# Attention of a transformer block: three score banks, one accumulator that VectorE copies out and inverts, and a shifted MLP order

### Which function is being tuned?

```python
# x (16, 2048, 1024) f32; 16 MLA heads, nope 64 + rope 32, value 64; D_FF 4096
def chunk_causal_attention(q, k, v):           # q, k (b, s, 16, 96), v (b, s, 16, 64)
    ...
    def one_block(args):
        qi, bi = args
        sc = jnp.einsum('bhqd,bkhd->bhqk', qi, k).astype(jnp.float32) * scale
        q_chunk = (bi * Q_BLOCK + jnp.arange(Q_BLOCK)) // CHUNK
        mask = key_chunk[None, :] <= q_chunk[:, None]
        sc = jnp.where(mask[None, None], sc, -jnp.inf)
        p = jax.nn.softmax(sc, axis=-1).astype(v.dtype)
        return jnp.einsum('bhqk,bkhd->bqhd', p, v)
...
    h = modulate(rms_norm(x, norm1_g[l]), shift1, scale1)
    proj = h @ w_in[l]
    ...
    y_a = gla_branch(...)                      # gated linear attention, 4 heads
    y_b = mla_branch(...)                      # calls chunk_causal_attention
    gates = jax.nn.sigmoid(merge_logits + b_merge[l])
    mixed = (gate_a * y_a + gate_b * y_b) @ w_out[l]
    x = x + gate1[:, None, :] * mixed
    h2 = modulate(rms_norm(x, norm2_g[l]), shift2, scale2)
    ff = jnp.square(jax.nn.relu(h2 @ mlp_w1[l])) @ mlp_w2[l]
    x = x + gate2[:, None, :] * ff
```

### What does the change do?

Scores get three banks and run three tiles ahead; the heads' accumulators share one bank. VectorE copies a finished accumulator to SBUF (`leave`), which frees the bank. In the first block of a sequence (j = 0) ScalarE still inverts the denominators by logarithm and exponential, now from the copy; from the second block on VectorE inverts them by a reciprocal. VectorE then multiplies in SBUF (`divide`), now also counted by a semaphore of its own. The order of ticks places F2's ticks earlier by half a tick and stretches A's, so that an F2 tick stands ahead of a head's first tile.

```diff
--- before.py
+++ after.py
@@ -30,6 +30,10 @@
 
 
 TICKS = {"RT": 1, "AD": 8, "NS": 5, "T": 4, "Wa": 12, "Wb": 18, "QG": 33, "Mg": 8, "WO": 8, "F1": 32, "F2": 64, "CV": 12}
+
+
+
+PHASE = {"A": (0.5, -1), "F2": (0.0, 0)}
 
 
 def ticks(stage, n):
@@ -72,7 +76,8 @@
         at = []
         for k, stream in enumerate(group):
             keys = [(s, n) for s, n in stream for _ in range(ticks(s, n))]
-            at += [((i + 0.5) / len(keys), k, i, key) for i, key in enumerate(keys)]
+            phase, length = PHASE.get(stream[0][0], (0.5, 0))
+            at += [((i + phase) / (len(keys) + length), k, i, key) for i, key in enumerate(keys)]
         seq += [key for _, _, _, key in sorted(at)]
     return seq
 
@@ -156,7 +161,7 @@
     + ["k_in%d" % i for i in range(3)] + ["v_in%d" % i for i in range(3)] + ["kr_in%d" % i for i in range(3)]
     + ["k_out%d" % i for i in range(4)] + ["v_out", "kr_out", "cs_out", "cs_in", "gate_in0", "gate_in1", "mk_out", "consts", "walpha", "pos", "x1_first",
        "rt_v", "rt_p", "rt_a", "prep_v", "prep_a", "prep_p", "ns_a", "ns_v", "ns_p", "w_a", "w_v", "w_p",
-       "q_a", "q_v", "q_p", "g_a", "g_v", "at_a", "at_t", "m_p", "o_p", "f1_p", "f2_t", "f2_p"]
+       "q_a", "q_v", "q_p", "g_a", "g_v", "at_a", "at_v", "at_t", "m_p", "o_p", "f1_p", "f2_t", "f2_p"]
     + ["cv_" + n for n in ("wukv", "win_m", "win_k", "win_v", "win_q", "win_g", "wuq", "win_ma", "win_mb",
                            "wgo", "wmo", "wout", "w1", "w2")]
 )
@@ -283,6 +288,7 @@
         kst = [big[:, 4096 + 512 * k:4096 + 512 * (k + 1)] for k in range(4)]
         qtm = [big[:, 3 * 2048 + 768 * k:3 * 2048 + 768 * (k + 1)].rearrange("p (h d) -> p h d", h=8) for k in range(4)]
         pts = [tmp[:, k // 2, 256 * (k % 2):256 * (k % 2) + 256].bitcast(BF16) for k in range(4)]
+        rden = lat_tm[0:64, :, :].rearrange("p a b -> p (a b)")[:, 0:2 * TB].bitcast(F32)
         ropeT = [tmp[:, 2 + k, 0:256].rearrange("p (h d) -> p h d", h=8) for k in range(2)]
         ropeU = [tmp[:, 2 + k, 256:512].rearrange("p (h d) -> p h d", h=8) for k in range(2)]
 
@@ -290,7 +296,7 @@
         PH = [p[:, :].bitcast(BF16) for p in PB]
 
 
-        rings = {"all": list(range(8)), "s": [4, 5], "o": [6, 7], "qg": [2, 3, 4, 5, 6, 7], "f1": [0, 1]}
+        rings = {"all": list(range(8)), "s": [4, 5, 6], "o": [7], "qg": [2, 3, 4, 5, 6, 7], "f1": [0, 1]}
         turn = {k: 0 for k in rings}
         uses = [0] * 8
         place = {}
@@ -794,11 +800,11 @@
                     ins = PE.matmul(PB[p][:, 0:w], lhsT=kbuf[g % 3][:, (k0 + kt) * 128:(k0 + kt + 1) * 128], rhs=qT[:, h, c0:TB], start=True, stop=True)
                     ins.then_inc(*fill(("s", n, h, kt)))
 
-                scores(*steps[0])
-                scores(*steps[1])
+                for s in range(3):
+                    scores(*steps[s])
                 for s, (h, kt) in enumerate(steps):
-                    if s + 2 < len(steps):
-                        scores(*steps[s + 2])
+                    if s + 3 < len(steps):
+                        scores(*steps[s + 3])
                     i = kt - j * NTT
                     c0 = 128 * i if i > 0 else 0
                     w = TB - c0
@@ -821,8 +827,7 @@
                     pe.wait_ge(*arrived(n, "wgo", c // 2))
                     feature_major(("ya", n, c), weights(n, "wgo", c // 2), 128 * (c % 2), ogT, "all")
                     pe.wait_ge(*arrived(n, "wmo", c // 2))
-                    pe.wait_ge(*freed(("O", n, 14)))
-                    pe.wait_ge(*freed(("O", n, 15)))
+                    pe.wait_ge(*at("at_v", (n, "O", 15)))
                     feature_major(("yb", n, c), weights(n, "wmo", c // 2), 128 * (c % 2), O, "all")
                     yield
 
@@ -1092,17 +1097,15 @@
                 NK = (j + 1) * NTT
                 steps = [(h, kt) for h in range(16) for kt in range(NK)]
 
-                def finish(h):
-                    o0 = 64 * (h % 2)
-                    ln = tmp[o0:o0 + 64, 2 + (h // 2) % 2, :]
-                    act.wait_ge(*full(("O", n, h)))
-                    if h >= 4:
-                        act.wait_ge(*freed(("O", n, h - 4)))
+                def invert(h):
+                    act.wait_ge(*freed(("O", n, h)))
+                    if h > 0:
+                        act.wait_ge(*at("at_v", (n, "O", h - 1)))
                     else:
-                        act.wait_ge(*at("q_p", (n, "rope", 7)))
-                    ACT.activation(out=ln, in_=PB[where(("O", n, h))][64:128, :], func=AF.Ln).then_inc(*up("at_a", (n, "ln", h)))
+                        act.wait_ge(*full(("lt", n, 1)))
+                    ACT.activation(out=rden, in_=tmp[64:128, 2 + h % 2, :], func=AF.Ln).then_inc(*up("at_a", (n, "ln", h)))
                     act.wait_ge(*at("at_a", (n, "ln", h)))
-                    ACT.activation(out=ln, in_=ln, func=AF.Exp, scale=-1.0).then_inc(*up("at_a", (n, "r", h)))
+                    ACT.activation(out=rden, in_=rden, func=AF.Exp, scale=-1.0).then_inc(*up("at_a", (n, "r", h)))
 
                 for s, (h, kt) in enumerate(steps):
                     i = kt - j * NTT
@@ -1115,10 +1118,11 @@
                         act.wait_ge(*at("q_v", (n, "sum", 23)))
                     act.wait_ge(*at("q_a", (n, "rsk")))
                     ACT.activation(out=pts[s % 4][:, 0:w], in_=PB[where(("s", n, h, kt))][:, 0:w], func=AF.Exp, scale=rsk[:, kt, h:h + 1]).then_inc(*free(("s", n, h, kt)))
-                    if kt == 1 and h > 0:
-                        finish(h - 1)
-                    yield
-                finish(15)
+                    if kt == 1 and h > 0 and j == 0:
+                        invert(h - 1)
+                    yield
+                if j == 0:
+                    invert(15)
                 yield
 
             def Mg(n):
@@ -1128,7 +1132,7 @@
                         if c >= 2:
                             act.wait_ge(*at("m_p", (n, c - 2)))
                         else:
-                            act.wait_ge(*freed(("O", n, 15)))
+                            act.wait_ge(*at("at_v", (n, "O", 15)))
                         ACT.activation(out=tmp[:, 2 * gi + c % 2, :], in_=PB[where(("gate", n, gi, c))][:, :], func=AF.Sigmoid, bias=cols[:, 16 + 8 * gi + c:17 + 8 * gi + c]).then_inc(*free(("gate", n, gi, c)))
                     yield
 
@@ -1420,19 +1424,43 @@
                 b, j = BLOCKS[n]
                 NK = (j + 1) * NTT
 
-                def finish(h):
+                def leave(h):
+
+                    if h == 0:
+                        dve.wait_ge(*at("q_p", (n, "rope", 7)))
+                    elif h > 1:
+                        dve.wait_ge(*at("at_v", (n, "O", h - 2)))
+                    dve.wait_ge(*full(("O", n, h)))
+                    DVE.tensor_copy(out=tmp[:, 2 + h % 2, :], in_=PB[where(("O", n, h))][:, :]).then_inc(*free(("O", n, h)))
+
+                def invert(h):
+                    dve.wait_ge(*freed(("O", n, h)))
+                    if h > 0:
+                        dve.wait_ge(*at("at_v", (n, "O", h - 1)))
+                    else:
+                        dve.wait_ge(*full(("lt", n, 1)))
+                    DVE.reciprocal(out=rden, in_=tmp[64:128, 2 + h % 2, :]).then_inc(*up("at_v", (n, "r", h)))
+
+                def divide(h):
                     o0 = 64 * (h % 2)
-                    dve.wait_ge(*at("at_a", (n, "r", h)))
+                    dve.wait_ge(*at("at_v", (n, "r", h)) if j > 0 else at("at_a", (n, "r", h)))
+                    dve.wait_ge(*freed(("O", n, h)))
                     if h == 0:
                         dve.wait_ge(*freed(("o", n, 3, 1)))
-                    DVE.tensor_tensor(out=O[o0:o0 + 64, h // 2, :], in0=PB[where(("O", n, h))][0:64, :], in1=tmp[o0:o0 + 64, 2 + (h // 2) % 2, :], op=ALU.mult).then_inc(*free(("O", n, h)))
+                    DVE.tensor_tensor(out=O[o0:o0 + 64, h // 2, :], in0=tmp[0:64, 2 + h % 2, :], in1=rden, op=ALU.mult).then_inc(*up("at_v", (n, "O", h)))
 
                 for h in range(16):
                     for kt in range(NK):
-                        if kt == 2 and h > 0:
-                            finish(h - 1)
+                        if kt == 2 and h > 0 and j == 0:
+                            divide(h - 1)
+                        if kt == NK - 1:
+                            leave(h)
+                            if j > 0:
+                                invert(h)
+                                divide(h)
                         yield
-                finish(15)
+                if j == 0:
+                    divide(15)
                 yield
 
             def Mg(n):
```

### Where does the old version spend its time?

One profiled execution on the slowest core, in us unless ns is written; L12 is line 12 of the kernel. 1 busy time (PEld: TensorE's weight loads), 2 busy tenths in 40 slices (PEclk: granted clock), 3 DMA queues, 4 the chain that ended last, 5 costly groups with the idle time before them and its releaser, 6 DMA issues.

```text
span 3600.2 us, 48406 instructions; the slowest of 8 cores (3576.8 to 3600.2 us)
## 1 busy us (share of the span) xinstructions
PE 2889.1 (80%) x13952; PEld 1269.4 (35%) x13952; DVE 978.5 (27%) x1782; ACT 1781.0 (49%) x3629; POOL 793.9 (22%) x956
## 2 busy tenths in 40 slices
PE   2466379568988789797798889898988789888888
PEld 0122134223443334432244434443443234432343
DVE  1224213421234112431023522432253113510110
ACT  0123334347246772477734652476257753577520
POOL 1002101420305012140021512231223011410132
PEclk8787679889999999899999999999999999999999
DMA  8978983974544345543354546453544354533544
GB/s 135 186 175 155 144 157 117 147 159 122 169 132 128 99 131 157 126 131 94 103 152 139 147 132 174 126 155 112 170 131 124 107 158 133 137 100 88 154 127 129
DMA packets 615618, 491.73 MB, mean 137 GB/s; under 512 B 131316, under 2 KB 564836, under 8 KB 614632
## 3 DMA queue, kind: packets, MB, share of 16 engines
q1 hardware_dynamic: 485008, 399.61, 40.0%
q0 software_dynamic: 21536, 67.25, 10.6%
q10 hardware_dynamic: 108824, 21.78, 3.2%
HBM read 485.77 MB, written 74.32 MB: 156 GB/s over the span
## 4 chain that ended last, share of the span: by engine, by line
PE 57%; ACT 11%; DMA 10%; issue 8%; POOL 4%; ACTq 4%; DVE 3%; SPq 1%; another core or an unknown queue 1%; DVEq 0%; POOLq 0%
PE ps_b L633 21%; PE ps_b L859 10%; ACT sb_tmp L1117 7%; PE ps_b L794 6%; PE ps_b L627 6%; PE ps_b L809 4%; PE ps_b L837 3%; DMA sb_actT<-w_ada 2%; DMA sb_slot<-win_s 2%; PE ps_b L593 2%; ACTq L1019 2%; DMA sb_slot<-w_s 2%; ACTq L1017 2%; DMA sb_big<-val_s 1%; DMA sb_slot<-wout_s 1%
## 5 line engine op out<-in xcount | busy, mean ns | idle before, releaser
L1117 ACT ACTIVATE sb_tmp<-ps_b,sb_rsk 128x512 bf16<-128x512 f32 (+3 forms) x1280 | 746.9, 621 | 297.6 <-PE ps_b L794 213.2
L633 PE MATMUL ps_b<-sb_hT,sb_slot 128*128 128x512 bf16 x3328 | 784.5, 386 | 136.2 <-ACT sb_tmp L1144 85.3
L794 PE MATMUL ps_b<-sb_qT,sb_big 100*128 100x512 bf16 (+3 forms) x1280 | 450.3, 358 | 242.4 <-ACT sb_tmp L1117 232.2
L859 PE MATMUL ps_b<-sb_slot,sb_actT 128*128 128x512 bf16 x2048 | 527.1, 385 | 4.6 <-DVE sb_tmp L1475 1.9
L633 PEld LDWEIGHTS ps_b<-sb_hT,sb_slot 128*128 128x128 bf16 x3328 | 317.7, 99 | 522.7 <-issue 184.6
L809 PE MATMUL ps_b<-sb_tmp,sb_big 128*128 128x512 bf16 (+3 forms) x1280 | 452.3, 360 | 41.8 <-DMA sb_big<-val_s 40.0
L1629 POOL TENSOR_TENSOR sb_actT<-sb_tmp 128x512 bf16<-128x512 f32 x256 | 265.2, 1039 | 653.2 <-ACT sb_tmp L1144 488.8
L627 PE MATMUL ps_b<-sb_slot,sb_hT 128*128 128x512 bf16 (+1 forms) x1536 | 348.5, 387 | 46.7 <-DMA sb_slot<-win_s 46.7
L1428 DVE TENSOR_TENSOR sb_R<-ps_b,sb_tmp 64x512 bf16<-64x512 f32 x128 | 87.4, 683 | 933.5 <-ACT sb_tmp L1105 933.4
L794 PEld LDWEIGHTS ps_b<-sb_qT,sb_big 100*128 100x128 bf16 x1280 | 126.1, 99 | 561.6 <-issue 495.7
L1643 POOL TENSOR_TENSOR sb_x<-sb_x,sb_tmp 128x512 f32<-128x512 f32 x64 | 80.8, 1267 | 913.3 <-DVE sb_tmp L1475 912.7
(11 more groups left out here) (155 smaller groups left out, 2877.2 us busy)
## 6 DMA issues: line engine op xcount, KB each, us to landing
sb_slot<-w_s SPq DMA_DIRECT2D x256, 512.0 KB, 5.2
sb_slot<-win_s SPq DMA_DIRECT2D x160, 512.0 KB, 5.1
sb_big<-val_s SPq DMA_DIRECT2D x56, 512.0 KB, 4.1
sb_actT<-w_ada SPq DMA_DIRECT2D x12, 2048.0 KB, 19.0
sb_R<-x SPq DMA_DIRECT2D x32, 512.0 KB, 5.8
w_s<-mlp_w POOLq DMA_DIRECT2D x16, 1024.0 KB, 22.2
sb_slot<-wgo_s SPq DMA_DIRECT2D x32, 512.0 KB, 5.7
sb_slot<-wmo_s SPq DMA_DIRECT2D x32, 512.0 KB, 5.8
```

Of the source, the lines that this page charges most:

```text
L633: ins = PE.matmul(PB[i][:, :], lhsT=wv[:, kc, c0:c0 + 128], rhs=src[:, kc, :], start=(kc == 0), stop=(kc == 7))
L794: ins = PE.matmul(PB[p][:, 0:w], lhsT=kbuf[g % 3][:, (k0 + kt) * 128:(k0 + kt + 1) * 128], rhs=qT[:, h, c0:TB], start=True, stop=True)
L859: ins = PE.matmul(PB[acc[tt]][:, :], lhsT=actT[:, f, tt * 128:(tt + 1) * 128], rhs=wv[:, i, :], start=(f == 0), stop=(f == 31))
L1117: ACT.activation(out=pts[s % 4][:, 0:w], in_=PB[where(("s", n, h, kt))][:, 0:w], func=AF.Exp, scale=rsk[:, kt, h:h + 1]).then_inc(*free((" ...
```

### What were the times without the change?

| quantity | value |
|---|---|
| time, median of 3 runs | 3619.79 us (3602.27 to 3643.31) |
| profiled execution | 3601.33 us, span 3600.2 us |
| spans of the 8 cores | 3576.8 to 3600.2 us, granted TensorE clock 0.924 to 0.930 |
| busy, TensorE (PE) matmul | 2889.1 us, 80% |
| busy, ScalarE (ACT) | 1781.0 us, 49% |
| busy, VectorE (DVE) | 978.5 us, 27% |
| busy, GpSimd (POOL) | 793.9 us, 22% |
| chain that ended last | PE 57%, ACT 11%, DMA 10%, issue 8% |

### What was predicted before the run?

In the six longer attention stages, ScalarE's exponentials and TensorE's scores wait for each other across two banks. 212 us less, 14 back, net about 195, of which 175 kept: 3619.8 - 175 = 3445 us, range 3380 to 3540.

### Faster or slower?

Run time went down by 3.9%.

The changed kernel takes 0.9611 of the time of the kernel before, 95% interval 0.9585 to 0.9636: 3.9% faster. On the 3619.79 us of before that is 3479 us (3619.79 x 0.9611). The profiled executions took 3601.33 us before and 3457.27 us after. Both kernels also have executions in which one half of the chip runs slower; the ratio leaves those out, so all comparisons here are of ratios and of profiled executions, not of medians.

What follows compares the result with a forecast made beforehand.

Steps and rivals of the forecast that it cites:

- 175 us forecast: Whole kernel: the gain kept from a net of about 195 us, since denser stages may meet loads or the clock.
- a third bank hides most of the short waits: Six longer attention stages: a third score bank holds one more exponential (0.685 us), hiding most idle spells behind MLP matmuls.
- the shifted MLP tick covers the copy: Before each next head's first product: the shifted 1.02 us MLP tick covers the single accumulator's copy, about 0.65 us.
- taking 117 us of inversion from ScalarE as a gain: Six longer stages: ScalarE loses a 0.59 us logarithm and 0.63 us exponential per head, 1.22 x 96 = 117 us.
- a reciprocal of up to 5 us hidden: VectorE, per head: a reciprocal up to about 5 us stays hidden if heads shrink from 7.9 to 7 us.
- the sizes by stage: Attention stages: second blocks 127 to about 112, third 185 to 143, last 225 to 176 us; first blocks about nothing.
- The forecast sum of 212 us for the six stages: Second, third and last blocks of both sequences: 2 x (15 + 42 + 49) = 212 us less.
- the 20 us that the forecast kept back: Whole kernel: of about 195 us net gain only 175 was kept, for denser stages may meet loads or the clock.
- what comes back behind the stages: Stage ends: the reciprocal stands before the merge, giving back 2 us x 7 = 14 us.
- Two sums of the forecast: Attention's share of the 3600 us span: eight stages 1175 us, the six with more than one block of keys 1079 us.
- the strongest way to slower: Six longer stages: a 12 us reciprocal makes heads last 13.4 us, 207 us more, 3827 us; chance of slower 0.06.

### Why was the prediction right in size and wrong in its parts?

The forecast was 3445 us, range 3380 to 3540, faster. Measured was a ratio of 0.9611 (0.9585 to 0.9636), 3479 us on the median before, so the direction held and the range held the time; of the 175 us forecast about 141 came.

**Main cause: the third score bank, with its copy hidden by the shifted order.** With two score banks and all other parts of the change kept, the kernel took 0.9897 of the time before: only 1.0% of the 3.9% was left. With three banks and the copy alone it took 0.9811, with the shifted order added 0.9654, and with the reciprocal added, which is the whole change, 0.9611. Before, TensorE waited 374 times for an exponential, 232.2 us in all. Most of these waits come from the two banks: during the four MLP matmuls (1.02 us) ScalarE ran through both ready banks and idled 0.61 us, and TensorE's score after the next two then needed a bank that ScalarE was only just reading, as here in the last stage:

```profile
3269.31 0.38 PE L794 MATMUL ps_b<-sb_qT,sb_big 100*128 100x512 bf16 x1 [0.33 <-ACT sb_tmp L1117]
```

With a third bank one more exponential (0.68 us) is in stock, and the waits fell to 129 (98.1 us) with three banks and the copy alone, and to 44 (106.6 us) in the changed kernel, where most of the rest comes from late sums of a norm: with the norm moved only 11.9 us remained. Two things were not run: the shifted order alone, and a third bank beside two accumulators, for which no bank is free.

**Right: a third bank hides most of the short waits.** The last stage of all has no norm beside it. Between its first and last exponential it took 220 us before and 161 us after; with two banks and the rest of the change kept it took 197 us, with three banks and ScalarE inverting 182 us. TensorE's waits for exponentials there fell from 39.0 to 0.5 us. So 36 of the 59 us go with the third bank, and 21 with the inversion's move; TensorE is then busy nearly all of the time (161.0 of 162.2 us).

**Right: the shifted MLP tick covers the copy.** The forecast said so with no price. With the old order alone restored the kernel took 0.9782, and TensorE waited 78.3 us for the copy, against 12.4 us. The copy was forecast at 0.65 us and took 0.69.

**Wrong: taking 117 us of inversion from ScalarE as a gain.** This term led the forecast. Those operations did leave ScalarE (its busy time in the second block's stage fell from 92.8 to 73.6 us), but with the inversion put back on ScalarE the kernel took 0.9654 instead of 0.9611. The inversion's move was worth 0.4%, hardly more than the intervals can tell from nothing. The term was not empty: without the move the eight stages took 35 us more. But that is far from 117 us, and about 22 us of it were paid back in the parts between the stages.

**Why it was worth so little, the step that was missing.** The forecast asked only whether VectorE's work for a head (4.7 us as measured) fits into a head's time, and called a reciprocal of up to 5 us hidden. It fits, but it was not hidden. The forecast did not ask what else stands in VectorE's and ScalarE's orders. During attention VectorE also sums the squares for the norm of the next block, and ScalarE takes the inverse root of that sum between two exponentials. A sum that finds the reciprocal (3.35 us) ahead of it comes late; ScalarE, which takes its instructions in order, stands still at a 0.29 us logarithm; the exponentials behind it are late, and TensorE stops. ScalarE's waits for these sums grew from 53.7 to 121.6 us, and with ScalarE inverting and the rest of the change kept they were 60.3 us: half of them go with the reciprocal. The other half has other causes, such as GpSimd's squares, which the sums add up and which come late behind GpSimd's additions for the MLP.

With the same operations, but the inverse root placed one norm tick behind its sum, the kernel took 0.937: a further 2.4% of the time before. TensorE's waits for exponentials fell from 106.6 to 11.9 us. In that arrangement the reciprocal is worth much: with it a profiled execution took 3358.78 us, with ScalarE inverting 3462.91 and another one 3443.84 us. These are single executions on different chips, and 31 us of the first difference lie behind the last stage, at a granted clock of 0.77 to 0.87 instead of 0.96; about 73 us are left (the last blocks' stages took 162 against 184 us). Whether the kernel before would also gain from the norm's move was not run.

**Wrong by this: the sizes by stage.** Second blocks were forecast to fall from 127 to about 112 us and stayed at 124 us; with the norm moved they took 111 and 107. Third blocks were forecast at 143 us and took 152; with the norm moved 132 and 131. Last blocks were forecast at 176 us and took 178 beside a norm and 161 without one: forecast 49 us less each, measured 50 and 59. The forecast sum of 212 us for the six stages came to 174 us. With the norm moved the same six fell by about 261 us (1065 to 804), more than the forecast. So the sizes by stage were too small for what banks and inversion can give, and the waits for the norm's sums were left out; these two errors, and the 20 us that the forecast kept back, partly cancel, and that the total came so near is in part luck.

**Too small: what comes back behind the stages.** The forecast took 2 us for each of seven stage ends, 14 us. The parts outside the stages took 28 us more, and about 22 of them go with the reciprocal: with ScalarE inverting, the six parts between the stages took 1452 us instead of 1474 (1447 before). One piece can be read: the last head's copy waits on VectorE behind MLP products, its reciprocal follows, and the merge's first product with attention's result waits:

```profile
918.14 0.68 DVE L1434 COPY sb_tmp<-ps_b 128x512 f32<-128x512 f32 x1
...
919.00 3.35 DVE L1442 RECIPROCAL sb_lat_tm<-sb_tmp 64x512 f32<-64x512 f32 x1 [0.17 <-DVE sb_tmp L1434]
...
922.45 0.69 DVE L1450 TENSOR_TENSOR sb_R<-sb_tmp,sb_lat_tm 64x512 bf16<-64x512 f32 x1
...
923.38 3.05 PE L639 MATMUL ps_b<-sb_R,sb_slot 128*128 128x512 bf16 x8 [4.42 <-DVE sb_R L1450]
```

The columns are start, length, engine, and the idle time before with who ended it; L1434 is the copy, L1442 the reciprocal, L1450 the multiply. That copy ended 5.4 us after the last value product (at 913.4 us), and the eight matmuls after the 4.42 us wait took 3.05 us instead of 1.89. With ScalarE inverting, TensorE ran the same matmuls without a wait. All such waits of TensorE for L1450 sum to 12.7 us. The rest of the 28 us was not separated.

**Two sums of the forecast were added wrongly.** It said that the eight attention stages take 1175 us and the six longer ones 1079. The windows of the trace add up to 1270 us (102 + 126 + 185 + 230 + 93 + 128 + 185 + 221) and 1075 us. No term of the forecast time hung on either; the second enters only the 3827 us of the strongest way to slower, which would be 4 us more.

**The strongest way to slower did not come.** It needed a reciprocal of 12 us; the chip took 3.35 us, within the 5 us that the forecast called hidden, though it was not hidden from the norm's sums. By the Trainium skill, page "VectorE: DVE Perf Modes", section "First, the fixed hardware budget", a reciprocal repeats its divide step eight times; no run here shows the steps one by one; it took 4.9 times the multiply of the same shape (3.35 against 0.68 us).

### What carries over to other kernels?

When two engines hand tiles back and forth and one of them also has a longer foreign job in its order (here 1.02 us of MLP matmuls), count the buffers by that job: two were short by less than one exponential (0.61 us of idle time against 0.68 us), and the third bank was worth 2.9%, taking 117 us of work from ScalarE 0.4%. Before moving a long operation to an engine that has room on average, list every short result that this engine owes to others in that stage: an in-order engine waiting for it holds up everything behind. Give such a result a tick of slack between its producer and its consumer; that cost nothing here and brought 2.4%.

### What did the runs show of the hardware?

The granted clock halved in the long stops of this kernel, and the return from them was paid as well. In the second block's stage of the changed kernel TensorE stood still for 6.3 us behind a late norm sum. There the granted clock was 0.50 (the lower level, 1.2 GHz), and for the first 4 us of work after it 0.51; then it was 1.00 (2.4 GHz) again:

```profile
840.00:848.00 8.00, 4.95 (x27) 2.33 (x25) 6.46 (x7) 2.30 (x5) 3.67 (x3) 1.00 0.60 200
848.90:855.20 6.30, 0.00 (x0) 0.01 (x1) 5.38 (x4) 1.24 (x4) 3.50 (x3) 0.50 0.23 73
855.20:859.20 4.00, 3.98 (x10) 1.52 (x11) 1.16 (x1) 2.30 (x4) 0.61 (x1) 0.51 0.00 0
859.50:870.00 10.50, 10.50 (x54) 4.89 (x52) 5.42 (x4) 7.51 (x14) 0.00 (x0) 1.00 0.18 59
```

The stop of 6.3 us at the same place of the second sequence shows 0.50 as well. The matmuls behind the stop, and some at the upper level:

```profile
856.03 0.63 PE L800 MATMUL ps_b<-sb_qT,sb_big 100*128 100x512 bf16 x1
856.46 0.63 PE L815 MATMUL ps_b<-sb_tmp,sb_big 128*128 128x512 bf16 x1
856.88 1.91 PE L864 MATMUL ps_b<-sb_slot,sb_actT 128*128 128x512 bf16 x4
...
859.55 1.02 PE L864 MATMUL ps_b<-sb_slot,sb_actT 128*128 128x512 bf16 x4
...
3181.85 0.38 PE L815 MATMUL ps_b<-sb_tmp,sb_big 128*128 128x512 bf16 x1
3182.07 0.38 PE L800 MATMUL ps_b<-sb_qT,sb_big 100*128 100x512 bf16 x1
```

Four matmuls took 1.91 us instead of 1.02, and starts of single matmuls of 512 columns were 0.43 us apart (856.03 to 856.46) instead of 0.22 (3181.85 to 3182.07, in the last stage). The Trainium skill, page "TensorE: Matmul & The Clock Gate", section "Wait — 56ns, not 53.3ns?", has 426.7 and 215.7 ns from start to start for the two; the trace agrees. So such a wait of TensorE costs more than its own length. That is a likely part of why moving the norm gained more (2.4%, about 87 us) than the 50 to 80 us that were expected from the waits alone: with the norm moved, in the third block's stage the granted clock was 1.00 instead of 0.94, and TensorE's busy time for the same work 129.4 instead of 136.1 us.
